# Cumulated-decay products issued at the end of the slot ahead in a hybrid GLA and SSD layer

**Trace summary.** The page is one execution under the profiler, slowest core; times in us unless marked ns, Lnnn a source line. Parts: engine busy times, 40 slices in busy tenths (PEclk is TensorE's granted clock), DMA queues, the critical chain, the costliest instruction groups (busy, mean ns, idle before and its releaser), DMA issues.

```text
span 747.5 us, 14791 instructions; the slowest of 8 cores (735.4 to 747.5 us)
## 1 busy us (share of the span) xinstructions
PE 580.9 (78%) x4758; PEld 424.1 (57%) x4758; DVE 432.5 (58%) x911; ACT 360.5 (48%) x731; POOL 146.0 (20%) x229
## 2 busy tenths in 40 slices
PE   1656856979988997998899789988995048947892
PEld 1434644668557865875686568566854037715631
DVE  2453354576676575657475857576663056688433
ACT  2456445654764557364636564665364024633220
POOL 4020011223211230122023102310300012324211
PEclk9977867999999998999899989999998569977997
DMA  8970789500130022003100300030006862445101
GB/s 249 344 243 1 121 133 175 152 1 2 57 114 1 2 88 82 2 1 114 58 1 20 123 31 1 2 112 3 1 1 101 28 109 62 112 113 153 29 29 39
DMA packets 18779, 56.31 MB, mean 75 GB/s; under 512 B 7200, under 2 KB 7760, under 8 KB 16272
## 3 DMA queue, kind: packets, MB, share of 16 engines
q1 hardware_dynamic: 14784, 38.49, 19.9%
q0 software_dynamic: 3776, 16.84, 9.9%
q10 hardware_dynamic: 144, 0.04, 0.1%
HBM read 50.63 MB, written 13.26 MB: 85 GB/s over the span
## 4 chain that ended last, share of the span: by engine, by line
PE 56%; DVE 14%; issue 12%; ACT 11%; DMA 5%; POOL 1%; DVEq 1%; ACTq 0%; SPq 0%; POOLq 0%
PE pb L769 14%; PE pb L556 11%; PE pb L792 8%; PE pb L781 7%; DMA convp<-xbc_raw 4%; PE pb L657 3%; PE pb L633 3%; PE pb L819 2%; DVE xr L1268 2%; DVE cacc L1268 2%; DVE xsT L1268 1%; PE pb L908 1%; ACT L978 1%; DVE y L1268 1%; ACT eb L978 1%
## 5 line engine op out<-in xcount | busy, mean ns | idle before, releaser
L556 PE MATMUL pb<-xnT,w_in_bf 128*128 128x256 bf16 (+1 forms) x1216 | 167.2, 291 | 44.4 <-ACT xsT L978 15.4
L556 PEld LDWEIGHTS pb<-xnT,w_in_bf 128*128 128x128 bf16 (+1 forms) x1216 | 119.0, 103 | 80.7 <-issue 55.0
L769 PE MATMUL pb<-xnT,w_in_bf 128*128 128x256 bf16 x1024 | 125.3, 277 | 0.8 <-DVE tmp L1503 0.7
L769 PEld LDWEIGHTS pb<-xnT,w_in_bf 128*128 128x128 bf16 x1024 | 100.3, 99 | 16.5 <-issue 2.4
L1673 POOL TENSOR_TENSOR mrgT<-tg 128x256 bf16<-128x256 f32 x64 | 51.2, 800 | 188.5 <-DVE tg L1268 186.4
L978 ACT ACTIVATE th<-pb 128x512 f32<-128x512 f32 x64 | 38.1, 595 | 84.1 <-PE pb L769 84.0
L1268 DVE SCALAR_TENSOR_TENSOR tg<-th,pb 128x512 f32<-128x512 f32 x64 | 43.8, 684 | 51.7 <-PE pb L781 39.8
L792 PE MATMUL pb<-wout,mrgT 128*128 128x512 bf16 x256 | 59.6, 387 | 0.5 <-POOL mrgT L1673 0.5
L1268 DVE SCALAR_TENSOR_TENSOR xsT<-xbc_raw,par,xsT 128x256 f32<-128x256 f32 x96 | 52.4, 545 | 11.5 <-ACT xsT L978 4.0
L978 ACT ACT_TABLE_LOAD x35 | 44.9, 1283 | 13.0 <-DMA xt<-xp 7.6
L978 ACT ACTIVATE xbc_raw<-pb 128x256 f32<-128x256 f32 x48 | 18.4, 384 | 59.4 <-PE pb L556 59.1
(11 more groups left out here) (231 smaller groups left out, 949.6 us busy)
## 6 DMA issues: line engine op xcount, KB each, us to landing
xt<-xp SPq DMA_DIRECT2D x16, 512.0 KB, 5.0
xr<-xp SPq DMA_DIRECT2D x16, 512.0 KB, 3.8
yp<-xr POOLq DMA_DIRECT2D x16, 512.0 KB, 3.0
wout<-w_units SPq DMA_DIRECT2D x4, 1024.0 KB, 13.4
w_in_bf<-w_in POOLq DMA_DIRECT2D x4, 1024.0 KB, 19.8
w_in_bf<-w_units SPq DMA_DIRECT2D x3, 1024.0 KB, 16.9
wbrg<-w_units SPq DMA_DIRECT2D x2, 1024.0 KB, 13.1
wbrs<-w_units SPq DMA_DIRECT2D x2, 1024.0 KB, 13.2
```

The source lines that it names most:

```text
L556: ins = eng.matmul(bank[b][0:m, 0:SC], lhsT=w_cols(name, kc, c0, m), rhs=xnT[s % 3][:, kc, :], start=kc == 0, stop=kc == 7)
L769: ins = eng.matmul(bv[:, j, :], lhsT=w_cols(gate, kc, (m % 4) * 128, 128), rhs=xnT[s % 3][:, kc, :], start=kc == 0, stop=kc == 7)
```

**Starting point.**

- median of 3 runs: 745.9 us (744.25 to 754.77)
- the profiled execution: 749.1 us, span 747.5 us on its slowest core (735.4 to 747.5 us over the cores)
- busy: TensorE matmul / weight load: 580.9 us (78%) / 424.1 us (57%)
- busy: VectorE / ScalarE / GpSimd: 432.5 us (58%) / 360.5 us (48%) / 146.0 us (20%)
- chain that ended last: PE 56%, DVE 14%, issue 12%, ACT 11%, DMA 5%
- `bcu` matmuls in all: 41.1 us, x256, mean 326 ns
- granted TensorE clock, mean on this core: 0.900
- granted clock 350 to 353 / 353 to 356 / 356 to 362 / 362 to 365 us: 1.00 / 0.94 / 0.50 / 0.92

**Task.**

```python
def ssd_recurrence(x, dt, A, Bh, Ch, h0):
    la = dt * A
    def step(h, inp):                       # one chunk
        cum = jnp.cumsum(lac, axis=1)
        decay = jnp.exp(jnp.where(mask, cum[:, :, None] - cum[:, None, :], -jnp.inf))
        scores = jnp.einsum('bihn,bjhn->bijh', cc, bc) * decay
        xdt = xc * dtc[..., None]
        y = jnp.einsum('bijh,bjhp->bihp', scores, xdt) + jnp.einsum(
            'bihn,bhpn->bihp', cc * jnp.exp(cum)[..., None], h)
        ...
        return h_new, y

y = y.reshape(Bsz, L, SSD_INNER) * jax.nn.silu(z)
y = rmsnorm(y.reshape(Bsz, L, SSD_GROUPS, ...), ssd_norm_g)      # the SSD norm
merged = jax.nn.sigmoid(gate_a) * (o @ w_br_gla) + jax.nn.sigmoid(gate_b) * (y @ w_br_ssd)
out = x + merged @ w_out
```

**Modification.**

`cum`, the two `bcu` and `ccol` of a chunk are taken from the head of its own slot and put at the end of the slot before, right ahead of that slot's `ysum`. Only chunk 0 keeps them at its head. The turns of the three short-lived PSUM banks follow the new order.

```diff
+def decays(c):
+
+    if c >= NT:
+        return []
+    s, ci = divmod(c, 2)
+    return [("cum", s, ci), ("bcu", s, ci, 0), ("bcu", s, ci, 1), ("ccol", s, ci)]
+
 def first_slot(s):
...
-    out = [("cum", *c), ("bcu", *c, 0), ("bcu", *c, 1)]
+    out = decays(0) if s == 0 else []
...
-    out += [("ccol", *c)] + rms + norm
+    out += rms + norm
...
-    out += [("ysum", *c)]
+    out += decays(2 * s + 1) + [("ysum", *c)]
     out += merge_steps(p, 6)
...
 def second_slot(s):
...
-    out = [("cum", *c), ("bcu", *c, 0), ("bcu", *c, 1), ("ccol", *c)] + rms + norm
+    out = rms + norm
...
-    out += [("ysum", *c)]
+    out += decays(2 * s + 2) + [("ysum", *c)]
     out += nx(("z", n, 3), ("zsil", n, 3))
```

**Effect.** New time over old: 1.036, so slower.

The changed kernel took 776.6 us (median of 4 runs, 775.2 to 777.9) against 749.3 us for the kernel before in the same comparison: ratio 1.036, 95% interval [1.027, 1.045]. It is slower, by some 27 us.

What follows compares the result with a forecast made beforehand. The prediction took TensorE as the busiest engine, waiting at second slots' ends for ScalarE's chain. Terms of 0 at first slots' ends and +3, +1.5, -2.0 and +0.8 us at second slots' ends gave about +3 us: 748.5 us, range 740 to 756.

Steps and rivals of the forecast that it cites:

- this chain: Second slot's end: the gate product starts ScalarE's chain; +1.0 us where it has no slack, +0.5 us where v was late.
- the moved products fill that hole: Second slot's end: moved products fill TensorE's 1.00 us wait for the squares; work behind comes 1.0 us later.
- The clock: Filling the idle stretch at second slots' ends may keep the higher clock level at three ends, worth up to 1.9 us each.
- The longer wait in the head may bring a fall: Head of the slot: the longer wait there may make the clock fall; no size given.
- The end of the first slot: TensorE is fed without a gap there, so moving the products only changes the order of its work: 0 us.
- The sum: Over seven second-slot ends, all terms together: about +3 us.
- an ordinary second slot's end: Four second-slot ends with about 1 us idle: +0.5 to +1.0 us each, say +3 us together.
- the first, which has no hole: First second-slot end, where the norm's sum hardly waited: +1.5 us.
- the term of -2.0 us: Last second-slot end, with 2.94 us idle before the norm's sum and no chain behind it: -2.0 us.

**Why the prediction was wrong.**

**The main cause.** The change made the kernel slower because, at the end of a second slot, it put the cumulated-decay products ahead of the gate product `wa`, whose result starts a chain on ScalarE (a table load, the gate's functions, the norms, the copies and decays of the next head) that TensorE has to wait for, and because in that place they were held up by a PSUM bank instead of fitting into the idle time there. Five superchunks on the slowest core became 25.2 us longer. Counted from the dt product, a small projection shortly ahead of the moved products, `wa` started 39.7 us later in all in place of 20.1 us. The stretch from that product to the first gate matmul of the next slot, where TensorE no longer waits, grew by 21.2 us; behind `wa` it grew by only 1.6 us. With only the last z projection and `wa` exchanged with the products the kernel took 756.3 us in place of 776.6 us, ratio 1.015 against 1.036; with products moved to the end of the second slot alone it was as slow as with the whole change, 772.0 us, ratio 1.035.

**Mechanism right, size wrong.** The prediction named this chain, and that it has little slack at the end of a second slot. It expected `wa` to come 1.0 us later at each such end, since 2.0 us of products would fill a hole of 1.0 us, in which TensorE waits for ScalarE's squares ahead of the norm's sum. Measured: the norm's sum came 4.97 us instead of 2.43 us after the dt product at an end at the higher clock, 2.5 us later, and `wa` also 2.5 us later (6.16 against 3.66 us). At an end where the clock is low, `wa` came 8.9 to 9.05 us after dt against 4.5 to 4.7 us, about 4.4 us later.

**The step that failed: "the moved products fill that hole".** At the ends that have both a hole and a gate product they do not. The first of them, the column product (decays per token), takes its turn on one of three PSUM banks, and in the new order the one before it on that bank is the a_lr product, the input of `wa`. ScalarE copies that out only after the squares, because the copy stands behind them in ScalarE's own order. So the product waited 1.38 us for a copy that itself comes behind what left the hole, and the sixteen passes of the two spread products (decays over all partitions) were added in full. At the last end, which has no a_lr product, the first product waited 0.61 us and the products did fill the hole. The prediction read what the hole waited for, but not what the moved products would wait for. With the two spread products, whose banks were free, issued before the column product, the hole was filled, `wa` was only 0.73 us late, and the kernel took 760.4 us, ratio 1.022. The Trainium skill, "Perfetto Trace Analysis", section "Matmuls", advises that independent matmul groups rotate through PSUM banks so that the evacuation of one overlaps the next; the trace agrees that the evacuation sets the pace, and shows that taking turns is not enough by itself: here the bank's turn came round 1.38 us before ScalarE had copied out what was in it.

**The clock.** The prediction hoped that the filled hole would keep the higher level at three ends, for up to 1.9 us each; the difference that it gives as source, 3.76 - 2.03 us, is 1.73 us. The wait stayed, the fall came at four of the five ends on the slowest core, and the slow passes (3.76 us in place of 2.03 us) now lay ahead of `wa`, in the path. With the hole truly filled the passes did run at the higher level (1.95 us at each of these ends, on every core). But a wait of 3.03 us for VectorE arose in the head, and the clock fell there: the two projections behind it took 1.86 us each in place of 1.03 us at one such end. "The longer wait in the head may bring a fall" held; it was not given a price. The Trainium skill, "TensorE: Matmul & The Clock Gate", Part 1, gives the array two levels, 1.2 and 2.4 GHz, set by how busy it has lately been; the windows agree in so far as the levels they come to rest at are 1.00 and 0.50, and the low ones follow these waits.

**The end of the first slot.** The prediction gave it 0 us. It cost 4.0 us over five superchunks, 0.8 us each (the rest of the superchunk grew from 251.8 to 255.8 us, in each run that has this move, and in no other). TensorE does lose no time at that end; but the merge steps behind the moved products end 2 us closer to the output projection, and the norm's chain on ScalarE and VectorE, which starts behind the last merge step, frees the projection's first bank later. In the changed kernel VectorE's add of the first half starts 4.0 us behind the projection's start, in place of 2.5 us, and TensorE waits 0.49 us ahead of the projection's second group, which names 0.5 of the 0.8 us; the rest is not named. With only this half of the change the kernel took 754.5 us, ratio 1.011 [1.003, 1.019].

**The sum.** Predicted were +3 us, with up to +1.0 us at an ordinary second slot's end and -2.0 us at the last. Measured were 21.2 us over five ends, 4.2 us each on average (2.2 us at the first, which has no hole and for which +1.5 us was predicted), and 0.8 us a superchunk from the first slot's end. The range, up to 756 us, had no room for the products being added in full. At the last end TensorE did gain the 2.0 us: from the start of the three projections ahead of that hole to the last transposes ahead of the next long wait it took 8.55 us in the changed kernel, and 10.57 us in a run with this end left as it was and the clock at its higher level. But the wait behind took the gain: VectorE there stands for 34.26 us until the output `convp` has been written, on the slowest core of either kernel, and TensorE waits for VectorE. From those projections' start to the end of TensorE's wait it was 44.56 us on the slowest core after the change and 44.57 us before (31.9 to 44.6 us and 30.6 to 44.6 us over the cores). So the term of -2.0 us does not show in the time.

**What stays open.** How the 4.2 us at an end divide between the order, the bank's turn and the clock is not shown one by one: the turn and the fall of the clock ahead of `wa` went away together, and no run put the copy of a_lr ahead of the squares on ScalarE. Of the 28.0 us between the two profiled spans, 2.8 us lie outside the five superchunks and are not accounted for. With `wa` back ahead of the products, and with the second slot's end left as it was, the stretch from the dt product to the first gate matmul was still 3.5 and 3.3 us longer over five superchunks than before the change; the clock falls at other places there, and no run isolates that.

**To carry to other kernels.**

Before moving work into an idle stretch, look at what the moved work itself will wait for: its buffer's previous owner in the new order, and where the engine that frees that buffer stands in its own queue. Then look at what starts the next engine's chain behind the hole; where the chain has no slack, what is placed ahead of that starter is paid in full (here 2.5 us an end at the higher clock, for 2.0 us of passes and the longer wait ahead of them), so work that starts a chain goes first. An idle stretch filled in one place may only move the idle time, and the fall of the clock, to the next.

**What was not expected of the hardware.**

The fall of the granted clock moved with the order of work. The same sixteen passes took 2.03 us at one end of a second slot and 3.76 us at another of the same run, before and after the change. With the hole filled they took 1.95 us at all such ends of the five superchunks, on every core, while projections in the head took 1.86 us, behind a wait of 3.03 us. How long the low level lasted differed for one order of work in one run. At the second and the fourth of these ends, core 0 (dt products at 209.7 and 352.9 us) and the slowest core have the same waits in the head, 3.10 and 3.03 us, and the clock falls behind them on both (0.52 on core 0 from 221 to 224 and from 365 to 368 us). On core 0 the second projection behind the wait is back at 1.03 us, on the slowest core it still takes 1.86 us, and the stretch from the dt product to the first gate matmul is 20.0 and 20.1 us on core 0 against 22.5 and 22.9 us.
